# Differential attention with two sets of score banks, one weighing pass and one bank for the values

**Trace summary.** One profiled execution on the slowest core, in us unless ns is written; L12 is line 12 of the kernel. 1 busy time (PEld: TensorE's weight loads), 2 busy tenths in 40 slices (PEclk: granted clock), 3 DMA queues, 4 the chain that ended last, 5 costly groups with the idle time before them and its releaser, 6 DMA issues. The chain is left out here.

```text
span 3184.5 us, 30649 instructions
## 1 busy us (share of the span) xinstructions
PE 2620.1 (82%) x11785; PEld 2115.3 (66%) x11785; DVE 1460.8 (46%) x1892; ACT 1086.5 (34%) x1399; POOL 212.6 (7%) x208
## 2 busy tenths in 40 slices
PE   4779997489992959879678998989875796789988
PEld 1554776468772846667567887777775675678876
DVE  1325564468885253634335552203476343355522
ACT  2211432157773223523324442132333233244421
POOL 0011000100001000000000000041254000000000
PEclk8889857689996965989889999999766898899999
DMA  4226500379993210014013332222100140123322
GB/s 172 68 91 238 177 1 14 134 289 392 392 392 130 87 44 2 1 64 131 33 37 84 93 106 73 76 90 81 68 1 1 57 139 33 45 76 100 99 73 86
DMA packets 249317, 339.86 MB, mean 107 GB/s; under 512 B 14304, under 2 KB 125672, under 8 KB 249192
## 3 DMA queue, kind: packets, MB, share of 16 engines
q1 hardware_dynamic: 242208, 315.27, 29.6%
q10 hardware_dynamic: 4680, 14.49, 1.2%
q0 software_dynamic: 2304, 8.39, 0.7%
HBM read 305.60 MB, written 32.51 MB: 106 GB/s over the span
## 5 line engine op out<-in xcount | busy, mean ns | idle before, releaser
L147 DVE TENSOR_TENSOR weight_slots_rounded<-weight_slots,weight_slots_rounded 128x2048 fp32r<-128x2048 f32 (+1 forms) x131 | 292.8, 2243 | 680.8 <-ACT weight_slots_rounded L137 680.7
L383 PE MATMUL psum<-weight_slots_rounded,features_high_rounded 128*128 128x512 f32 (+1 forms) x1600 | 496.2, 393 | 46.1 <-PEq L192 35.4
L137 ACT CAST weight_slots_rounded<-weight_slots 128x2048 fp32r<-128x2048 f32 (+1 forms) x146 | 272.0, 1871 | 732.3 <-DMA weight_slots<-in_ffn_w_down 184.7
L2143 PE MATMUL psum<-features_high_rounded,weight_slots_rounded 128*128 128x512 f32 x1408 | 438.1, 392 | 1.5 <-PEq L192 1.5
L383 PEld LDWEIGHTS psum<-weight_slots_rounded,features_high_rounded 128*128 128x128 f32 x1600 | 304.7, 192 | 109.8 <-issue 47.9
L383 PE MATMUL psum<-weight_slots_rounded,features_low_rounded 128*128 128x512 f32 (+1 forms) x800 | 313.3, 392 | 0.0
L2143 PEld LDWEIGHTS psum<-features_high_rounded,weight_slots_rounded 128*128 128x128 f32 x1408 | 266.9, 190 | 58.1 <-issue 2.0
L2143 PE MATMUL psum<-features_low_rounded,weight_slots_rounded 128*128 128x512 f32 x704 | 276.2, 392 | 0.0
L1422 DVE TENSOR_TENSOR weight_slots_rounded<-weight_slots,experts_weights_high 128x2048 fp32r<-128x2048 f32 x102 | 232.5, 2291 | 53.5 <-ACT experts_weights_high L1355 52.5
L383 PE MATMUL psum<-weight_slots_rounded,ffn_hidden_high 128*128 128x512 f32 x704 | 223.4, 398 | 19.3 <-PEq L192 19.3
L1355 ACT CAST experts_weights_high<-weight_slots 128x2048 fp32r<-128x2048 f32 x102 | 194.2, 1907 | 83.9 <-PE psum L1293 25.1
(11 more groups left out here) (559 smaller groups left out, 4122.7 us busy)
## 6 DMA issues: line engine op xcount, KB each, us to landing
weight_slots<-in_ffn_w_up SPq DMA_DIRECT2D x88, 512.0 KB, 5.2
weight_slots<-in_w_gate SPq DMA_DIRECT2D x34, 1024.0 KB, 9.7
weight_slots<-in_w_up SPq DMA_DIRECT2D x34, 1024.0 KB, 9.8
weight_slots<-in_w_down SPq DMA_DIRECT2D x34, 1024.0 KB, 8.7
weight_slots<-in_w_ada SPq DMA_DIRECT2D x24, 1024.0 KB, 8.9
weight_slots<-in_ffn_w_down SPq DMA_DIRECT2D x20, 1024.0 KB, 5.0
weight_slots<-in_xa_w_kv SPq DMA_DIRECT2D x16, 1024.0 KB, 5.2
weight_slots<-in_hgrn_w_in SPq DMA_DIRECT2D x16, 1024.0 KB, 5.3
```

The lines of the kernel that those rows point to most:

```text
L137: self.nc.scalar.copy(self.hi(n, shape), self.raw(n, shape)).then_inc(self.rounded, 1)
L147: eng.tensor_tensor(self.lo(n, shape), self.raw(n, shape), self.hi(n, shape).bitcast(F32), ALU.subtract).then_inc(self.split, 1)
L383: mm = nc.tensor.matmul(core.PS[:, 4 * half + b, 0:cols], a, wt, start=k == 0 and i == 0, stop=k == last_k and i == 2)
L2143: mm = nc.tensor.matmul(bank(m, g), wt, a[:, k, :], start=k == 0 and x == 0, stop=k == KT - 1 and x == 2)
```

**Old kernel.**

| | before |
|---|---|
| median of three runs | 3186.34 us (3182.15 to 3191.32) |
| the profiled execution's own time | 3186.26 us |
| its span | 3184.5 us |
| TensorE matmuls busy, over the span | 82% |
| VectorE, ScalarE busy | 46%, 34% |
| first scores of the stage start | 379.27 us |
| first exponentials, last exponentials start | 383.3, 487.4 us |
| last drain of the values starts | 497.12 us |
| last pass of the stage on VectorE starts | 502.30 us |
| mean granted clock, 340 to 381, 400 to 480, 530 to 540 us | 0.99, 0.50, 1.00 |

**Computes.**

```python
def _diff_core(q1, q2, k1, k2, v, lam):
    scale = C_DQ ** -0.5
    p1 = jax.nn.softmax(jnp.einsum('bqhd,bkhd->bhqk', q1, k1).astype(jnp.float32) * scale, axis=-1)
    p2 = jax.nn.softmax(jnp.einsum('bqhd,bkhd->bhqk', q2, k2).astype(jnp.float32) * scale, axis=-1)
    w = p1 - lam * p2
    return jnp.einsum('bhqk,bkhe->bqhe', w.astype(v.dtype), v)

def diff_out(o, gsub, lam_init):
    Bn, L, H, dv = o.shape
    return (rmsnorm(o, gsub) * (1.0 - lam_init)).reshape(Bn, L, H * dv)
```

**Modification.** Two sets of three score banks are used in turn; the two maps of a unit share the middle bank of their set. Scores are issued two units ahead, and so are their maximum and exponentials. The weights are formed in place with one pass, which leaves out the division by the first sum; that division is made on the values' output when a block is drained. Turned weights go through one bank, four blocks and then two, and ScalarE copies both parts. The values of all blocks of tokens go to bank 7. Squares and their sums are taken block by block in the drain. Cut to its core:

```diff
@@ -1012,17 +1012,21 @@
     scale = 32 ** -0.5
     keys = S + 2 * P
     units = [(b, h) for b in range(TB) for h in range(4)]
+    pr, wT = (x[:].rearrange("p k n -> p (k n)")[:, 0:n * keys].rearrange("p (u i n) -> p u i n", u=2, n=keys)
+              for x, n in ((core.free, 4), (core.hT, 2)))
     with stage(core, "diff") as s:
-        free = core.free[:].rearrange("p k n -> p (k n)")
-        pr, wt = (free[:, 2 * i * keys:2 * (i + 1) * keys].rearrange("p (a n) -> p a n", a=2) for i in range(2))
-        wT = s.sb("weights_turned", [P, 2, keys])
         o = s.sb("out", [P, TB * 4, 64])
         sq = s.sb("squares", [P, TB * 4, 64])
         ss, rt, ri = (s.sb(x, [P, TB * 4]) for x in ("sum_squares", "root", "inverse_root"))
-        mx, nm, den, rd, lr = (s.sb(x, [P, 2, 2]) for x in ("max", "neg_max", "sums", "inverse", "scaled_inverse"))
-        scored, maxed, exped, weighed, turned, copied_a, copied_v, pved, chain_v, drained, meaned, rooted = (
-            s.sem(x) for x in ("scored", "maxed", "exped", "weighed", "turned", "copied_a", "copied_v", "pved", "chain_v",
-                               "drained", "meaned", "rooted"))
+        mx, nm = (s.sb(x, [P, 2, 2]) for x in ("max", "neg_max"))
+        den, rd, ratio = s.sb("sums", [P, 2, TB * 4]), s.sb("inverse", [P, 4]), s.sb("ratio", [P, 2, 2])
+        scored, maxed, exped, weighed, turned, copied, pved, chain_v, drained, meaned, rooted, shared = (
+            s.sem(x) for x in ("scored", "maxed", "exped", "weighed", "turned", "copied", "pved", "chain_v",
+                               "drained", "meaned", "rooted", "shared_bank"))
+
+        def scores(u):
+
+            return PS[:, 3 * (u % 2):3 * (u % 2) + 3, :].rearrange("p a n -> p (a n)")
 
         @s.block.sync
         def _(sp):
@@ -1032,69 +1036,76 @@
         def _(pe):
             def score(u):
                 b, h = units[u]
-                for i in range(2):
+                if u >= 2:
+                    pe.wait_ge(exped, 2 * (u - 1))
+                at = 3 * (u % 2)
+                for i, bank, c0, k0, n in ((0, 1, 0, S, 2 * P), (1, 2, 0, 2 * P, S), (0, 0, 0, 0, S), (1, 1, 2 * P, 0, 2 * P)):
+                    part = slice(64 * (h % 2) + 32 * i, 64 * (h % 2) + 32 * i + 32)
+                    if i and bank == 1:
+                        pe.wait_ge(shared, u + 1)
+                    mm = nc.tensor.matmul(PS[:, at + bank, c0:c0 + n], qT[part, h // 2, b * P:(b + 1) * P], kT[part, h // 2, k0:k0 + n],
+                                          start=True, stop=True, tile_position=(64 * (h % 2) + 32 * i, 0))
+                    if not i and bank == 1:
+                        mm.then_inc(shared, 1)
+                mm.then_inc(scored, 1)
+
+            def turn_weights(u, n0, n1):
+                if n0:
+                    pe.wait_ge(copied, 2 * u + 1)
+                else:
+                    pe.wait_ge(weighed, u + 1)
                     if u:
-                        pe.wait_ge(exped, 2 * (u - 1) + i + 1)
-                    part = slice(64 * (h % 2) + 32 * i, 64 * (h % 2) + 32 * i + 32)
-                    q = qT[part, h // 2, b * P:(b + 1) * P]
-                    pos = (64 * (h % 2) + 32 * i, 0)
-                    nc.tensor.matmul(PS[:, 2 * i, :], q, kT[part, h // 2, 0:S], start=True, stop=True, tile_position=pos)
-                    nc.tensor.matmul(PS[:, 2 * i + 1, 0:2 * P], q, kT[part, h // 2, S:keys], start=True, stop=True,
-                                     tile_position=pos).then_inc(scored, 1)
-
-            def turn_weights(u):
-                pe.wait_ge(weighed, u + 1)
-                if u >= 1:
-                    pe.wait_ge(copied_a, u)
-                    pe.wait_ge(copied_v, u)
-                for i in range(6):
-                    mm = nc.tensor.transpose(PS[:, 4 + i // 4, (i % 4) * P:(i % 4 + 1) * P],
-                                             wt[:, u % 2, i * P:(i + 1) * P], core.ident)
+                        pe.wait_ge(copied, 2 * u)
+                for n in range(n0, n1):
+                    mm = nc.tensor.transpose(PS[:, 6, (n - n0) * P:(n - n0 + 1) * P], pr[:, u % 2, 0, n * P:(n + 1) * P], core.ident)
                 mm.then_inc(turned, 1)
 
             def values(u):
                 b, h = units[u]
-                pe.wait_ge(copied_a, u + 1)
-                pe.wait_ge(copied_v, u + 1)
-                if h == 0 and b >= 2:
-                    pe.wait_ge(drained, b - 1)
+                pe.wait_ge(copied, 2 * u + 2)
+                if h == 0 and b:
+                    pe.wait_ge(drained, b)
                 for i in range(6):
                     if i < TB:
                         val = proj[:, i, OFF["cv"] + 64 * h:OFF["cv"] + 64 * h + 64]
                     else:
                         val = projc[:, i - TB, 512 + 64 * h:512 + 64 * h + 64]
-                    mm = nc.tensor.matmul(PS[:, 6 + b % 2, 64 * h:64 * h + 64], wT[:, u % 2, i * P:(i + 1) * P], val,
+                    mm = nc.tensor.matmul(PS[:, 7, 64 * h:64 * h + 64], wT[:, u % 2, 0, i * P:(i + 1) * P], val,
                                           start=i == 0, stop=i == 5)
                 mm.then_inc(pved, 1)
 
             score(0)
+            score(1)
             for u in range(len(units)):
-                if u + 1 < len(units):
-                    score(u + 1)
-                turn_weights(u)
+                if u + 2 < len(units):
+                    score(u + 2)
+                turn_weights(u, 0, 4)
                 if u:
                     values(u - 1)
+                turn_weights(u, 4, 6)
             values(len(units) - 1)
 
         @s.block.scalar
         def _(act):
-            def copy(u):
-                act.wait_ge(turned, u + 1)
+            def exps(u):
+                act.wait_ge(maxed, u + 1)
+                if u >= 2:
+                    act.wait_ge(turned, 2 * (u - 1))
+                for i in range(2):
+                    nc.scalar.activation(pr[:, u % 2, i, :], scores(u)[:, i * keys:(i + 1) * keys], ACT.Exp, bias=nm[:, u % 2, i:i + 1],
+                                         scale=scale, accum_out=den[:, i, u:u + 1]).then_inc(exped, 1)
+
+            exps(0)
+            exps(1)
+            for u in range(len(units)):
+                act.wait_ge(turned, 2 * u + 1)
                 if u >= 2:
                     act.wait_ge(pved, u - 1)
-                nc.scalar.copy(wT[:, u % 2, 0:4 * P], PS[:, 4, :]).then_inc(copied_a, 1)
-
-            for u in range(len(units)):
-                act.wait_ge(maxed, u + 1)
-                if u:
-                    act.wait_ge(weighed, u)
-                for i in range(2):
-                    flat = PS[:, 2 * i:2 * i + 2, :].rearrange("p a n -> p (a n)")[:, 0:keys]
-                    nc.scalar.activation(pr[:, i, :], flat, ACT.Exp, bias=nm[:, u % 2, i:i + 1], scale=scale,
-                                         accum_out=den[:, u % 2, i:i + 1]).then_inc(exped, 1)
-                if u:
-                    copy(u - 1)
-            copy(len(units) - 1)
+                nc.scalar.copy(wT[:, u % 2, 0, 0:4 * P], PS[:, 6, :]).then_inc(copied, 1)
+                if u + 2 < len(units):
+                    exps(u + 2)
+                act.wait_ge(turned, 2 * u + 2)
+                nc.scalar.copy(wT[:, u % 2, 0, 4 * P:keys], PS[:, 6, 0:2 * P]).then_inc(copied, 1)
             act.wait_ge(meaned, 1)
             nc.scalar.activation(rt[:], ss[:], ACT.Sqrt).then_inc(rooted, 1)
 
@@ -1102,39 +1113,43 @@
         def _(v):
             link = Chain(v, chain_v)
 
-            def copy(u):
-                v.wait_ge(turned, u + 1)
+            def top(u):
+                v.wait_ge(scored, u + 1)
+                link(nc.vector.tensor_reduce(mx[:, u % 2, :], scores(u).rearrange("p (i n) -> p i n", i=2), AX.X, ALU.max))
                 if u >= 2:
-                    v.wait_ge(pved, u - 1)
-                nc.vector.tensor_copy(wT[:, u % 2, 4 * P:keys], PS[:, 5, 0:2 * P]).then_inc(copied_v, 1)
+                    v.wait_ge(exped, 2 * (u - 1))
+                nc.vector.tensor_scalar(nm[:, u % 2, :], mx[:, u % 2, :], -scale, None, ALU.mult).then_inc(maxed, 1)
+
+            def weigh(u):
+                v.wait_ge(exped, 2 * (u + 1))
+                link(nc.vector.reciprocal(ratio[:, u % 2, 0:1], den[:, 1, u:u + 1]))
+                link(nc.vector.scalar_tensor_tensor(ratio[:, u % 2, 1:2], ratio[:, u % 2, 0:1], lam[:, 0:1], den[:, 0, u:u + 1],
+                                                    ALU.mult, ALU.mult))
+                nc.vector.scalar_tensor_tensor(pr[:, u % 2, 0, :], pr[:, u % 2, 1, :], ratio[:, u % 2, 1:2], pr[:, u % 2, 0, :],
+                                               ALU.mult, ALU.add).then_inc(weighed, 1)
 
             def drain(b):
+                link(nc.vector.reciprocal(rd[:], den[:, 0, 4 * b:4 * b + 4]))
                 v.wait_ge(pved, 4 * (b + 1))
```

(34 more changed lines are left out.)

**After the run.** New time over old: 1.0036, so close to no change.

| | before | after |
|---|---|---|
| median, 20 runs each | 3184.85 us (3181.13 to 3191.32) | 3196.37 us (3187.36 to 3203.98) |
| ratio | | 1.0036, 95% interval 1.003 to 1.0043 |
| the profiled execution's own time, its span | 3186.26, 3184.5 us | 3193.53, 3191.7 us |
| mean granted clock, profiled execution | 0.868 | 0.863 (0.863 also the median of the 20 runs) |
| first scores of the stage to its last VectorE pass | 379.27 to 502.30: 123.0 us | 379.50 to 506.72: 127.2 us |

The kernel became 11.5 us slower. The stage itself shows 4.2 us of it. One of the 20 executions of the changed kernel had a mean clock of 0.867 and took 3187.36 us; the other 19 had 0.861 to 0.864 and a median of 3196.4 us.

A forecast was written before the change was run, and what follows sets the result against it. The prediction took TensorE at half clock to bound the kernel where the change acts. Stalls of 9.7 us, less 4.5 at the ends and 1.5 in the units, gave +3.7 us: 3190 us, range 3166 to 3198 us.

The forecast's parts named there:

- TensorE bounds the stage at half clock: In the changed stage, TensorE works scores, turning and values end to end, 6.88 us a unit at granted clock 0.50.
- freeing the loop of score, maximum and exponentials: The loop from score back to score also takes 6.88 us; freeing it alone gives perhaps 0.1 us a unit.
- One bank for all values: First values of blocks 1, 2 and 3 wait for the previous block's drain: 3.2 us idle TensorE each, 9.7 us.
- The ends: From the last exponentials' start to the last passes, earlier chain work and squares and sums by blocks save 4.5 of 16 us.
- the units 1.5: Over the stage's units, freeing the score loop saves perhaps 0.1 us each, 1.5 us in all.
- The sum: For the whole kernel, stalls less the savings at the ends and in the units: +3.7 us, giving 3190 us.
- The likeliest class: Whole kernel's time within 0.3% of before, chance 0.57.
- a wait between the matmuls of the scores: In the stage's scores, a wait costs the matmuls their overlap; the only way to clearly slower, chance 0.18.
- The strongest other way: A new rhythm lifts the stage's clock to full; units take about 4.9 us, kernel near 3165 us; one chance in four.

**Why the prediction was right about the stage and short on the sum.**

**The measured outcome.** The change costs 11.5 us (ratio 1.0036) for two reasons. Inside its stage, three stalls of TensorE outweigh what is gained: the stage went from 123.0 to 127.2 us. Outside it, some 7 us more go with a lower granted clock (mean 0.863 instead of 0.868): in the two traces the stretch from 1937 us to the last matmuls of the feed-forwards takes 1243.6 us instead of 1236.8, and the same matmuls (4737 and 4738 records) keep TensorE busy for 1064.3 us instead of 1057.2. This is a split by size, and not the course of the two traces: there the 4.2 us of the stage had shrunk to 0.5 by 1937 us, and nearly all of the difference arose behind it.

**TensorE bounds the stage at half clock, and freeing the loop of score, maximum and exponentials gives little: right, with some luck in the size.** A unit without a drain went from 6.88 to 6.78 us, 0.1 us as forecast; the clock stayed at 0.50. But the 0.1 us lies within the scores, which are now issued in another order and take 2.86 us to the turning instead of 2.96; turning and values stayed at 3.92 us. TensorE was busy all the time in the units before, so the freed loop itself gave nothing that shows. The Trainium skill, "TensorE: Matmul & The Clock Gate", Part 1, says that the default state is throttled and that activity releases the throttle. The traces agree with two levels, 0.50 and 1.00, but matmuls that kept TensorE busy for all of 40 us (400 to 440 us, before) stayed at 0.50.

**One bank for all values stalls TensorE three times, 3.2 us each, 9.7 in all: right.** The first values of a block must wait until VectorE has drained the block before, and that drain stands behind a maximum and a weighing. The trace after shows a unit of 10.16 us against 6.78, so 3.4 us, and 9.1 us of waits for the drain. From the start of the turning to the end of the drain it is 4.0 us, as reckoned (420.49 to 424.49); the values start 4.15 us behind the turning's start, where they start 0.91 us behind it in a unit without a drain (0.75 was reckoned). With the drain put ahead of the maximum and the weighing the stage became 9.5 us shorter and the kernel 10.3 us faster; with the drain put between them the waits fell to 4.9 us and the kernel to 3191.6.

**The ends give 4.5 us back, the units 1.5: near.** Without the stalls the stage is 5.3 us shorter than before, where these two terms make 6.0. Some 1.2 are 13 units at 0.09 to 0.1, which leaves about 4.1 for the ends. Of these, 1.6 are squares and sums taken by blocks: from the start of the last drain to that of the last pass it is 3.58 us instead of 5.18. The other 2.5 are by subtraction alone.

**The sum, "9.7 - 4.5 - 1.5 = +3.7 us, 3190 us": this is the step that failed.** It was right for the stage (4.2 us) and carried to the end of the kernel as if the rest stood still; it has no term for the granted clock of the other stages, and the rest lost 7 us. 3196.37 us is inside the range of 3166 to 3198, but by its width. The likeliest class, within 0.3%, was narrowly missed; the outcome is "slower", which had a chance of 0.18. The only way to it that the prediction named, a wait between the matmuls of the scores that costs them their overlap, did not come: they take 2.93 us.

That the loss belongs to the clock and not to the length of the stage is seen on four sides. The old stage, held back by three artificial waits until it took 126.6 us, kept its mean clock (0.867) and lost about what its stage shows (3189.6 us; 4.1 us by the ratio for 3.6). The new stage without stalls, 5.3 us shorter than the old, had the low clock in ten of 11 executions and gained nothing in the median (3186.0 us); in the one with 0.869 it took 3178.2 us. The kernel before, unchanged, ran at a mean clock of 0.867 or more in 47 of 63 executions, median 3184.3 us, and below it in 16, median 3190.4 us: 6 us between two levels of one and the same program. And at the low level alone the changed kernel lies 6.0 us above the kernel before and the one without stalls 3.9 under it, where the stages give +4.2 and -5.3.

An attempt to give the clock back reached half of it. With 75 useless transposes for idle TensorE ahead of the turning at 2470 us, all executions of the kernel before, the changed one and the one without stalls had 0.866 to 0.870. The changed kernel fell to 3193.2 us and the one without stalls to 3182.3 us; the kernel before took 3186.7. The differences to it (6.4 us by the medians or 5.1 by the ratios, and -4.4 or -1.6) came nearer to those of the stages. The stretch behind 1937 us took 1240.2 to 1240.5 us in all three, between the 1236.8 to 1237.0 us of traces at the high clock and the 1243.6 to 1243.8 of those at the low one.

**The strongest other way, a rise of the clock within the stage, 3165 us: did not come.** It was the right quantity in the wrong place: the clock weighed more than the stage, but 2000 us later and the other way.

**What stays open.** Why the new stage's program leans to the low clock (19 of 20 executions of the changed kernel, 10 of 11 with the drain first, 11 of 11 with the drain between, against 16 of 63 before) is not known. The distance from VectorE's last group of passes to the turning at 2470 us does not tell it: 5.50 us before and 5.52 in the changed kernel (2464.43 to 2469.93, 2464.88 to 2470.40, weight loads), but also 5.52 us in the kernel with the drain first (2456.24 to 2461.76), whose turning took 4.99 us as before. Nor is it known whether one or two of the microseconds have another source.

**What to carry to other kernels.**

When a change takes away a second bank, look where the only drain stands in the queue of the engine that does it: here two operations of other units ahead of a 0.42 us drain cost three stalls of 3 us, and its order in the queue alone was worth 10 us. Where an engine is busy all the time, as TensorE was here at half clock, look for what shortens its own work: the freed dependence bought nothing that shows. And where a change is worth a few tenths of a percent, compare the mean granted clock of all executions before the time is laid on the lines that were edited.

**What the runs showed of the hardware.**

- TensorE stayed at half clock from 380 to 490 us, busy without a gap from 400 to 480 us (80.00 of 80 us), in a mix of scores on 32 rows, transposes and matmuls of 64 columns; 32 transposes of 128 x 128 behind 25 us of idle time raised it after some 3 us in one trace and 6 us in another.
- One program had two levels of mean granted clock, 0.868 and 0.863, some 6 us apart in 3184; how often each came differed from one set of executions to the next (3 of 27, 13 of 21 and 0 of 15 executions of the kernel before on the low one).
- Useless transposes in idle time raised the clock, but the kernel before did not gain by it: its turning went from 4.99 to 3.69 us, the first two matmuls behind it from 0.70 to 1.19 us, and the kernel took 3186.7 us. What is won at one rise can be lost at a later one.
- The mean granted clock alone does not give the time: with and without these transposes the kernel before had 0.868, and the stretch from 1937 us on took 1240.2 and 1236.8 us.
